# Expert results scattered by indirect transfer into rows ordered by choice and token, combined by plain loads, with the front of attention reordered

### What does this kernel compute?

```python
def moe_ffn(xs, router_w, router_bias, exp_w1, exp_w3, exp_w2, sh_w1, sh_w3, sh_w2):
    scores = jax.nn.sigmoid((xs @ router_w).astype(jnp.float32))
    ...
    _, idx = lax.top_k(jnp.where(emask, sel, -jnp.inf), TOP_K)      # TOP_K = 6
    w = jnp.take_along_axis(scores, idx, axis=1)
    w = (w / jnp.sum(w, axis=-1, keepdims=True) * ROUTED_SCALE).astype(xs.dtype)
    ...
    xg = xs_pad[slot_tok].reshape(n_blocks, EXPERT_BLOCK, D)        # rows of each expert, in blocks of 128
    def expert_block(args):
        xb, e = args
        return swiglu(xb, exp_w1[e], exp_w3[e], exp_w2[e])          # (silu(x @ w1) * (x @ w3)) @ w2
    yg = lax.map(expert_block, (xg, blk_e)).reshape(P, D) * slot_w[:, None]
    routed = jax.ops.segment_sum(yg, slot_tok, num_segments=T + 1)[:T]
    return routed + swiglu(xs, sh_w1, sh_w3, sh_w2)

def mla_keys_values(h, wkv_a, kv_norm, wkv_b, rope):
    kv_a = h @ wkv_a
    c_kv, k_pe = kv_a[..., :KV_LORA_RANK], kv_a[..., KV_LORA_RANK:]
    if rope is not None:
        k_pe = apply_axial_rope(k_pe, cos, sin)
    kv = (rmsnorm(c_kv, kv_norm) @ wkv_b).reshape(B, L, N_HEADS, QK_NOPE_DIM + V_HEAD_DIM)
    ...
```

### What does the change do?

Every block of results is now written by an indirect transfer that GpSimd issues, to row choice * 512 + token of `y_rows`; rows past a block's end have an index out of bounds and are not written, so that nothing has to be zeroed. The list `place_i` of such rows comes from the same matmuls as the list of tokens, which is its low nine bits. GpSimd issues the scatter of expert u-2 after the gather of expert u. ScalarE evicts small blocks by two copies to 64 partitions. The combine's 24 tiles are plain loads, issued by ScalarE. In the front of attention the queries' projections come before those of the keys, the small rotary products are split into two column tiles, the load and the scaling of the modulation row come later, and the early modulation units alternate between two buffers.

```diff
+                def scatter(u, n, w):
+                    pool.wait_ge(m["y_ev"], w + 1)
+                    nc.gpsimd.tensor_copy(dst_i[:, n:n + 1], place_i[:, ds(u, 1)]).then_inc(dst_rdy, 1)
+                    pool.wait_ge(dst_rdy, u + 1 + i * E)
+                    nc.gpsimd.tensor_tensor(tick[0:1, 8 * i + 5:8 * i + 6], zero[0:1, 0:1], zero[0:1, 0:1], ALU.add)
+                    big = nc.gpsimd.value_load(big_i[0:1, ds(u, 1)], min_val=0, max_val=1)
+
+                    def rows(p):
+                        pool.indirect_dma_start(out=y_rows, out_offset=bass.IndirectOffsetOnAxis(ap=dst_i[0:p, n:n + 1], axis=0),
+                                                in_=yb[n][0:p], in_offset=None, bounds_check=K * T - 1, oob_is_err=False).then_inc(y_out[n], 16)
+
+                    with nc.gpsimd.If(big > 0):
+                        rows(128)
+                    with nc.gpsimd.Else():
+                        rows(64)
+
                 gather(0, 0, xg_in[0])
                 gather(1, 1, xg_in[1])
-                with nc.gpsimd.Fori(0, E // 2 - 1) as g:
+                for u in range(2, 4):
+                    pool.wait_ge(xgT_ps, u - 1 + i * E)
+                    gather(u, u % 2, xg_in[u % 2])
+                    scatter(u - 2, u % 2, place(u - 2))
+                with nc.gpsimd.Fori(0, E // 2 - 2) as g:
                     for r in range(2):
-                        pool.wait_ge(xgT_ps, g * 2 + (1 + r) + i * E)
-                        gather(g * 2 + (2 + r), r, xg_in[r])
+                        pool.wait_ge(xgT_ps, g * 2 + (3 + r) + i * E)
+                        gather(g * 2 + (4 + r), r, xg_in[r])
+                        scatter(g * 2 + (2 + r), r, g * 2 + place(2 + r))
...
-                pool.wait_ge(rows_rdy, i + 1)
-                for n in range(TT * K):
-                    t, q = n // K, n % K
-                    if n >= 6:
-                        pool.wait_ge(comb_used, n - 5 + i * TT * K)
-                    pool.indirect_dma_start(out=comb[n % 6], out_offset=None, in_=y_rows,
-                                            in_offset=bass.IndirectOffsetOnAxis(ap=row_i[:, q * TT + t:q * TT + t + 1], axis=0))\
-                        .then_inc(comb_in[n % 6], 16)
-
-
-            pool.wait_ge(lat_rdy, 8)
-            for n in range(2):
-                nc.gpsimd.memset(sq[:, n], 0.0).then_inc(zero_rdy, 1)
-            pool.wait_ge(zero_rdy, 2)
-            zeros = sq[:, :, :].rearrange("p a t -> p (a t)").unsqueeze(1).to_broadcast([128, E // 4 + XMAX // 2, D])
-            for n in range(2):
-                pool.dma_start(y_rows[64 * E:ROWS, :].rearrange("(a p u) d -> p a u d", p=128, a=2)[:, n], zeros).then_inc(zero_out, 16)
...
                     if big:
                         A(yb[par], bank(4, 2), ACT.Copy).then_inc(m["y_ev"], 1)
                     else:
-                        A(yb[par][:, 0:512], bank(4), ACT.Copy).then_inc(m["y_ev"], 1)
-                    a.wait_ge(m["y_ev"], n + 1)
-                    p = 128 if big else 64
-                    rows = y_rows[0:p * E, :].rearrange("(p e) d -> p e d", e=E)
-                    for half in range(2):
-                        src = yb[par][:, half * 512:(half + 1) * 512] if big else yb[par][64 * half:64 * half + 64, 0:512]
-                        a.dma_start(rows[:, ds(u, 1), half * 512:(half + 1) * 512].rearrange("p e d -> p (e d)"), src)\
-                         .then_inc(y_out[par], 16)
+                        A(yb[par][0:64, 0:512], bank(4)[0:64], ACT.Copy)
+                        A(yb[par][0:64, 512:D], bank(4)[64:128], ACT.Copy).then_inc(m["y_ev"], 1)
...
+                for n in range(2):
+                    a.wait_ge(y_out[n], 8 * E * (i + 1))
+                for n in range(TT * K):
+                    t, q = n // K, n % K
+                    if n >= 6:
+                        a.wait_ge(comb_used, n - 5 + i * TT * K)
+                    a.dma_start(comb[n % 6], y_rows[q * T + t * 128:q * T + (t + 1) * 128, :]).then_inc(comb_in[n % 6], 16)
...
-        AG = [("kv", 0, C, 0), ("kv", 0, C, 1), ("pe", 0, C, 2), ("kv", C, T, 0), ("kv", C, T, 1), ("pe", C, T, 2)] + \
-             [("q", C, T, m) for m in range(QL // 128)]
+        AG = [("kv", 0, C, 0), ("kv", 0, C, 1), ("pe", 0, C, 2)] + [("q", C, T, m) for m in range(QL // 128)] + \
+             [("pe", C, T, 2), ("kv", C, T, 0), ("kv", C, T, 1)]
...
-            for part in range(6):
+            for part in FIRST:
+                project(0, part)
                 if part == 2:
-                    pe.wait_ge(lat_rdy, 8)
-                project(0, part)
+                    latent_sum(len(LSQ) - 1)
```

More of the change, by code:

```diff
@@ L63 @@
 for _n, _w in (("ident", 128), ("sel", 2), ("iota", 128), ("before", G * G), ("upper", 128), ("upto", E),
-               ("next", 1), ("rope", T)):
+               ("next", 1), ("step", K * T // 128), ("rope", T)):
     CST[_n] = (_at, _at + _w)
@@ L115, in build @@
         idx = sb("idx", [128, E + XMAX], i32)
+        place_i = sb("place_i", [128, E + XMAX], i32)
         col_i = sb("col_i", [128, 2], i32)
-        row_i = sb("row_i", [128, K * TT], i32)
+        dst_i = sb("dst_i", [128, 2], i32)
         unit_i = sb("unit_i", [1, XMAX + 1], i32)
@@ L145, in build @@
         AT = (12288, AW, AW + 4096, 0, 4096, 8192)
-        mod_tile = [ring[:, at:at + 4 * D].rearrange("p (j d) -> p j d", j=4) for at in AT]
+        mod_tile = [home.rearrange("p (j d) -> p j d", j=4) for home in [ring[:, at:at + 4 * D] for at in AT] + [work[:, 0:4 * D]]]
         wo_sb = ring[:, 0:DC * D].rearrange("p (c f) -> p c f", c=DC)
@@ L204, in build @@
         cmpb = few(TT * G * G)
-        pos_k, base_k, blk_k, at_k, unit_k, off_k, row_k, main_k = (cmpb[:, n * NK:(n + 1) * NK] for n in range(8))
+        pos_k, base_k, blk_k, at_k, unit_k, off_k = (cmpb[:, n * NK:(n + 1) * NK] for n in range(6))
         rank = few(TT * G)
@@ L336, in unit_home, with pj_at @@
             if u < EARLY:
-                return 0, u + 1
+                return (0, 0, u // 2 + 1) if u % 2 == 0 else (6, 1, u // 2 + 1)
             if u < LATE:
-                return 1 + (u - EARLY) % 2, (u - EARLY) // 2 + 1
+                n = 1 + (u - EARLY) % 2
+                return n, n, (u - EARLY) // 2 + 1 + (EARLY // 2 if n == 1 else 0)
             n = (u - LATE) % 3
-            return 3 + n, (u - LATE) // 3 + 1 + (EARLY if n == 0 else (LATE - EARLY) // 2)
+            return 3 + n, n, (u - LATE) // 3 + 1 + (EARLY // 2, (EARLY + LATE - EARLY) // 2, (LATE - EARLY) // 2)[n]
         NB = 3
         BC_BANK = (5, 6, 2, 2, 2, 2, 2)
-        AG = [("kv", 0, C, 0), ("kv", 0, C, 1), ("pe", 0, C, 2), ("kv", C, T, 0), ("kv", C, T, 1), ("pe", C, T, 2)] + \
-             [("q", C, T, m) for m in range(QL // 128)]
-        LAT = [(1, C, [0, 1], lambda j: ckv[:, j, 0:C], "kvn"), (2, T, [3, 4], lambda j: ckv[:, j, C:KEYS], "kvn"),
-               (0, T, [6, 7, 8, 9], lambda j: qa[:, j, :], "qn")]
+        AG = [("kv", 0, C, 0), ("kv", 0, C, 1), ("pe", 0, C, 2)] + [("q", C, T, m) for m in range(QL // 128)] + \
+             [("pe", C, T, 2), ("kv", C, T, 0), ("kv", C, T, 1)]
+        LAT = [(1, C, [0, 1], lambda j: ckv[:, j, 0:C], "kvn"), (0, T, [3, 4, 5, 6], lambda j: qa[:, j, :], "qn"),
+               (2, T, [8, 9], lambda j: ckv[:, j, C:KEYS], "kvn")]
+        FIRST = (2, 3, 0, 1, 4, 5)
+        def pj_at(m, part):
+            return 6 * m + (part if m else FIRST.index(part)) + 1
         LSQ = [g for _, _, gs, _, _ in LAT for g in gs]
@@ L382, in load_unit @@
             def load_unit(u):
-                at, n = unit_home(u)
-                if u < EARLY:
-                    sp.wait_ge(modt_used, u)
+                at, n, _ = unit_home(u)
+                if u == EARLY:
+                    sp.wait_ge(modt_used, EARLY)
+                elif u == LATE:
+                    sp.wait_ge(modt_used, LATE)
                 elif u >= LATE + 3:
                     sp.wait_ge(modt_used, u - 2)
-                elif EARLY + 2 <= u < LATE:
+                elif EARLY + 2 <= u < LATE or 2 <= u < EARLY:
                     sp.wait_ge(modt_used, u - 1)
-                sp.dma_start(mod_tile[at].rearrange("p j d -> p (j d)"), mod_t[u]).then_inc(modt_in[at % 3], 16)
+                sp.dma_start(mod_tile[at].rearrange("p j d -> p (j d)"), mod_t[u]).then_inc(modt_in[n], 16)
             def load_moe(i):
@@ L448, in _ @@
             sp.dma_start(ring[:, AW:AW + DC * (QL + KVW)], w_a).then_inc(aw_in, 16)
+            sp.dma_start(cs_row, c_row.partition_broadcast(128)).then_inc(crow_in, 16)
             sp.wait_ge(modrow_ps, 3)
@@ L452, in _ @@
             sp.wait_ge(modrow_ps, 4)
+            sp.wait_ge(modcol_ps, 4)
             for u in range(EARLY):
@@ L534, in moe @@
                 many = nc.gpsimd.value_load(unit_i[0:1, XMAX:XMAX + 1], min_val=0, max_val=XMAX)
-                with nc.gpsimd.If(many > 0):
[L536 to L549, removed]
-                with nc.gpsimd.If(many > 0):
```

(169 more changed lines are left out.)

36 lines of the change are left out of this document (10 added, 26 removed).

### Where does the old version spend its time?

The page is one execution under the profiler, slowest core; times in us unless marked ns, Lnnn a source line. Parts: engine busy times, 40 slices in busy tenths (PEclk is TensorE's granted clock), DMA queues, the critical chain, the costliest instruction groups (busy, mean ns, idle before and its releaser), DMA issues.

```text
span 2194.6 us, 30702 instructions
## 1 busy us (share of the span) xinstructions
PE 1838.0 (84%) x9312; PEld 952.4 (43%) x9313; DVE 878.0 (40%) x1540; ACT 464.1 (21%) x826; POOL 368.0 (17%) x556
## 2 busy tenths in 40 slices
PE   5989999888999888887981997879988899988942
PEld 3455555444444444444431442344544444444521
DVE  1555656455322222221216598574322222222235
ACT  4144444221111111010111454231111111110102
POOL 0010000001111111111105387001111111111122
PEclk9999999999999999999995998889999999999985
DMA  9497011256899999999979002264999999999954
GB/s 396 168 356 295 1 39 77 115 202 258 307 421 394 401 398 396 398 403 393 384 280 344 30 1 115 99 250 174 361 408 400 397 398 409 397 400 396 395 175 164
DMA packets 94960, 625.09 MB, mean 285 GB/s; under 512 B 16048, under 2 KB 16176, under 8 KB 56880
## 3 DMA queue, kind: packets, MB, share of 16 engines
q1 hardware_dynamic: 43920, 499.70, 56.9%
q0 software_dynamic: 26112, 79.72, 10.0%
q10 hardware_dynamic: 24864, 44.84, 5.7%
HBM read 563.38 MB, written 76.28 MB: 291 GB/s over the span
## 4 chain that ended last, share of the span: by engine, by line
PE 55%; DMA 21%; DVE 8%; issue 4%; POOL 3%; ACT 2%; DVEq 0%; ACTq 0%; SPq 0%; POOLq 0%
DMA ring<-in 19%; PE PS L1005 10%; PE PS L1011 9%; PE PS L1215 5%; PE PS L1032 5%; PE PS L1018 5%; PE PS L1043 3%; PE PS L1233 3%; PE PS L934 3%; PE PS L996 3%; POOL work L558 2%; PE PS L987 2%; PE PS L952 2%; PE PS L962 2%; DMA y_rows<-work 1%
## 5 line engine op out<-in xcount | busy, mean ns | idle before, releaser
L1011 PE MATMUL PS<-ring,work 128*64 128x256 f32 x3360 | 413.7, 402 | 112.9 <-issue 110.4
L1011 PEld LDWEIGHTS PS<-ring,work 128*64 128x64 f32 x3360 | 246.4, 144 | 256.0 <-issue 159.4
L1397 DVE TENSOR_TENSOR work<-work,PS 64x256 f32<-64x256 f32 x105 | 44.4, 423 | 522.5 <-ACT work L641 518.9
L1018 PE MATMUL PS<-ring,work 128*64 128x512 f32 x840 | 204.9, 609 | 3.1 <-ACT work L667 2.6
L1005 PE MATMUL PS<-ring,work 128*128 128x512 f32 x368 | 164.9, 601 | 15.5 <-issue 8.9
L510 POOL COPY col_i<-idx 128x1 int32 (+1 forms) x128 | 23.2, 181 | 841.3 <-PE PS L1043 827.3
L1402 DVE COPY work<-PS 128x1024 f32<-128x1024 f32 x128 | 156.8, 1225 | 12.4 <-PE PS L1043 2.2
L516 POOL DMA_INDIRECT work<-h_rows,col_i x128 | 124.8, 975 | 166.6 <-issue 166.6
L641 ACT ACTIVATE work<-PS 64x256 f32<-64x256 f32 x105 | 39.5, 376 | 482.2 <-PE PS L1011 480.0
L1043 PE MATMUL PS<-cst,work 128*128 128x128 f32 x1040 | 140.8, 278 | 0.0
L1043 PEld LDWEIGHTS PS<-cst,work 128*128 128x128 f32 x1040 | 113.3, 141 | 54.1 <-issue 53.7
(11 more groups left out here) (238 smaller groups left out, 2171.8 us busy)
## 6 DMA issues: line engine op xcount, KB each, us to landing
ring<-in SPq DMA_DIRECT2D x154, 2048.0 KB, 17.4
ring<-in SPq DMA_DIRECT2D x128, 1024.0 KB, 18.1
y_rows<-sq POOLq DMA_DIRECT2D x2, 14336.0 KB, 57.9
y_rows<-work ACTq DMA_DIRECT2D x210, 128.0 KB, 9.1
ring<-in SPq DMA_DIRECT2D x3, 4096.0 KB, 13.6
ring<-in SPq DMA_DIRECT2D x4, 3072.0 KB, 12.1
y_rows<-work ACTq DMA_DIRECT2D x46, 256.0 KB, 10.9
h_rows<-work ACTq DMA_DIRECT2D x8, 512.0 KB, 15.5
```

Of the source, the lines that this page charges most:

```text
L1011: last = mm(bank(6)[64 * q:64 * q + 64, 0:F], lhs(c)[:, 0:64], w13(s)[:, q, c, :], start=(c == 0), stop=(c == DC - 1), tile_position=(0, 6 ...
L1018: last = mm(bank(4)[64 * q:64 * q + 64, :], actT[par][:, kk, 0:64], w2(s)[:, kk, q * 512:(q + 1) * 512], start=(kk == 0), stop=(kk == 1), ...
```

### How fast was the old version?

| what | value |
|---|---|
| median of 3 runs | 2202.14 us (2197.51 to 2206.18) |
| the profiled execution's own time | 2196.35 us |
| its span | 2194.6 us |
| TensorE busy | 1838.0 us, 84% |
| VectorE busy | 878.0 us, 40% |
| ScalarE busy | 464.1 us, 21% |
| GpSimd busy | 368.0 us, 17% |
| chain that ended last | TensorE 55%, DMA 21%, VectorE 8%, GpSimd 3% |
| moved by DMA | 625.09 MB, 285 GB/s on average |

### What was predicted before the run?

The prediction took the expert loop, its DMA engines nearly full with weight loads, to bound the kernel; 2202 + 645 for the closed loop - 15 for front and combines gave about 2832 us, range 2620 to 3060.

### Did it help?

Slower: a run takes 44.2% more time than it did.

The changed kernel takes 3176.01 us (median; 3168.16 to 3185.55) against 2200.9 us for the kernel before: slower, with a ratio of 1.442 (95% interval 1.439 to 1.445), 975 us more. That is outside the predicted range, on the predicted side.

What follows compares the result with a forecast made beforehand.

Steps and rivals of the forecast that it cites:

- a loop of one turn: Expert loops: scatter of u-2 ahead of gather of u+1 makes 14 to 14.5 us a turn against 9.1, 645 us more.
- The rival that the time stays near 2183 us: Expert loops: gathers still land in time, weights bind, front and combine gains stand alone; faster by over 0.5% given 0.06.
- 8.5 us of steps: Expert loop, one turn: turning rows, down product, two evictions, scatter and gather's issue, without the landing, sum to 8.5 us.
- The turning of rows: Expert loop, TensorE: turning the rows of u+1 was put at 1.1 us a turn.
- the down product: Expert loop, TensorE: down product of u-1, run after turning the rows of u+1, put at 1.9 us.
- The landing: Expert loop, gather's landing: 8.8 us in the middle under full DMA load, estimated at 5.5 us with slower turns.
- The steps on GpSimd and ScalarE: Expert loop: scatter about 2.7 us, 1.6 to the gather's issue, two evictions of 0.6 in place of one.
- The small gains: Front and combines: about 8 us from reordering the front, at most some 5 us per layer from plain loads; 15 off.
- the zero fill: Under attention, off the path: its removal was given no gain.

### Why was the prediction right in its direction and wrong in its size?

**The main cause, foreseen and shown: the gather stands behind the scatter's wait.** The prediction said that GpSimd, which runs its program in order, cannot issue the gather of expert u+1 before the scatter of u-2, that this scatter waits for an eviction, and that TensorE computes the next result to evict only after it has turned the rows of u+1, so that a loop of one turn closes. The chip confirmed it three ways. In the trace of the changed kernel TensorE's matmuls wait 917 us for gathered rows, where they waited for none. With the same scatters issued two experts later the kernel took 2208.4 us in place of 3176.0, so the order of issue is 968 of the 975 us lost. And with only the wait put into the kernel before, stores left plain, it took 2703.8 us (one run), 503 us more than before: the wait by itself closes the loop, and the scatter makes it longer. The Trainium skill's page "DMA: Bandwidth & Descriptors" (section "Anatomy of one DMA — SWDGE (gpsimd) path") says that DMA engines do not wait on semaphores; any wait happens on the issuing sequencer before dispatch. The trace agrees: GpSimd's copy of the scatter's index starts only when the eviction is over, after 13.37 us of idling, and the gather's issue begins 4.5 us behind the start of that copy.

**The rival that the time stays near 2183 us** because gathers still land in time did not hold: they landed faster than before (6.8 us in the middle against 8.8), and still too late, because they were issued too late. (With the 15 us of gains that the prediction's own sum takes, this rival's time would be 2187 us.)

**Where it failed: the loop's terms were sized from a kernel without the loop.** The prediction summed 8.5 us of steps and an estimated landing of 5.5 us to 14 to 14.5 us a turn, and so 645 us for both loops; measured were 17.4 us a turn on average, and the loops grew by 1000 us. Which terms were too small is read from one turn between two small experts, which lasted 18.77 us from one turning of rows to the next; in the middle such turns took 17.6. The 4.8 us between 14.0 and 18.77 are these.

- *The clock.* The turning of rows, put at 1.1 us, took 1.9 until the next step, and the down product, put at 1.9, took 3.7: 2.6 us together, and in the middle of all turns between two small experts 1.7 (1.9 and 2.8 us). Both prices came from a stretch in which TensorE hardly paused (granted clock 0.97 from 495 to 1000 us). In the new loop it idles about 9 us for rows just before them, and the granted clock is 0.75 on average from 1000 to 1500 us, so part of the work runs at the lower of the two levels, 1.2 GHz. With TensorE kept multiplying constants until the rows came, after small experts, the granted clock was 0.99, the two steps took 1.09 and 1.94 us, the gathers landed no sooner (7.1 us in the middle against 6.8), and the kernel took 3039.0 us in one run in place of 3176.0. Turns with a large expert's up product, which got no such work, fell too, from 14.8 to 13.2 us. So some 137 us of the loss, at the least, are the clock's. The Trainium skill's page "TensorE: Matmul & The Clock Gate" (section "Part 1: The HAM clock gate") says that the array's clock is halved after idling and restored by activity; the trace agrees, with 0.68 granted over the turn read here. The loop places the halved work where it counts, on the chain, while the up product runs during the scatter and the gather, off the chain: it ended 9 us before the rows came.
- *The landing.* Put at 5.5 us, since slower turns would unload the DMA engines, it took 7.2 us in the turn read here and 6.8 in the middle of all gathers. The engines were indeed unloaded (0.55 busy from 1000 to 1500 us). The kernel before with the wait alone, without scatters, had a landing of 4.8 us in the middle although its DMA engines were busier (0.77 from 495 to 1000 us), so the scatter just ahead of the gather in the same queue is the likely reason; it differs also in the length of its turns, so the scatter's share is not separated. By the Trainium skill's page "DMA: Bandwidth & Descriptors" (section "Anatomy of one DMA — SWDGE (gpsimd) path"), a transfer by this path takes about 2.0 us plus its bytes at 436 GB/s, which as an estimate from the page is 2.6 us for 64 rows of 4 KB; the fastest gather in the trace landed in 2.8 us, the middle one well above it.
- *Handing over* between engines, left out of the sum, came to some 0.3 us.

The steps on GpSimd and ScalarE were sized right within 0.2 us: 2.7 us for the scatter, 1.75 for the gather until its issue (put at 1.6), two evictions of 0.59.

**The small gains were sized about right in sum.** The prediction took 15 us off for front and combines; the traces show 4.8 us in the front (put at 8) and 1.9 and 5.9 us in the two combines, 12.6 in all, of which the stretches behind the combines lost 1.7 again. Leaving out the zero fill moved nothing that the time shows: from 135 to 400 us the DMA engines are 0.10 busy in place of 0.35, and TensorE is busy 249.1 us against 249.5.

### What carries over to other kernels?

Before an issue with a wait is put on an in-order engine, look for what stands behind it: if the later issue feeds the work that ends the wait, the pipeline's depth is gone, however little the new work costs. Lay the loop out once as a chain, count how many turns it spans, and move the waiting issue back until its wait is over when its turn comes; here two experts were worth 968 us. And price the steps of such a chain as they run after a wait, not as they run in a full pipeline.

### What did the runs show of the hardware that was not expected?

TensorE's short bursts between waits cost up to twice their price: 8 matmuls that turn rows took 1.97 us after 9 us of idling and 1.09 us when useless work had filled the gap, and a kernel with 8.9 us of extra matmuls in most turns ran 137 us faster (one run). A fill that ended 2.67 us before the rows came helped little: the turning took 1.48 us and the down product 3.20, against 1.97 and 3.68 with no fill, and the granted clock, 1.00 during the fill, was 0.66 over these two. The landing of an indirect gather of 64 or 128 rows spread widely. It took 2.7 to 10.6 us, 4.8 in the middle, where no scatter shared its queue and the DMA engines were 0.77 busy, and 2.8 to 12.9 us, 8.9 in the middle, in the kernel with the scatter two experts later, whose DMA engines were 0.94 busy.
